# Cast weight units read and written in pieces of 1024 elements, laid out with gaps

### What is the reference?

```python
def reference(x, c, ada_w, ada_b, norm_gains, ...):
    c_act = jax.nn.silu(c)
    for i in range(DEPTH):
        mod = c_act @ ada_w[i] + ada_b[i]
        sh_m, sc_m, g_m, sh_f, sc_f, g_f = jnp.split(mod, N_ADA, axis=-1)
        h = modulate(rms_norm(x, norm_gains[i, 0]), sh_m, sc_m)
        if i % N_MIXERS == 0:
            h = short_conv_mixer(h, conv_w_in[j], conv_w[j], conv_w_out[j])
        else:
            h = chunked_rel_attention(h, attn_w_qkv[j], attn_rel_bias[j], attn_w_out[j])
        x = x + g_m[:, None, :] * rms_norm(h, norm_gains[i, 1])
        h = modulate(rms_norm(x, norm_gains[i, 2]), sh_f, sc_f)
        h = swiglu(h, ffn_w_gate_up[i], ffn_w_down[i])
        x = x + g_f[:, None, :] * rms_norm(h, norm_gains[i, 3])
    return x
```

### What does the change do?

Each row of a unit is held in DRAM as up to four pieces of 1024 float32 elements, each followed by 16 unused elements. Both kinds of cast name the pieces on the reading side, and view the writing side in pieces of 1024 bf16 elements (2 KB) as well; the written addresses stay as they were. The host fills the new layout.

```diff
+PIECE, GUARD = 1024, 16
...
-        self.wunits = self.dram_in("wunits", [len(UNITS), 128, KC * 512])
+        self.wunits = self.dram_in("wunits", [len(UNITS), 128, 4, PIECE + GUARD])
...
     def pool_program(self):
         e, w = self.nc.gpsimd, Waits(self.nc.gpsimd)
 
+        def pieces(ap):
+            return ap.rearrange("p (a b) -> p a b", b=PIECE)
+
...
-            e.dma_start(out=to, in_=self.wunits[UNIT_AT[name], :, 0:nk * width]).then_inc(
+            e.dma_start(out=pieces(to), in_=self.wunits[UNIT_AT[name], :, 0:nk * width // PIECE, 0:PIECE]).then_inc(
                 self.w_cast[s].sem, self.w_cast[s].add(key))
...
-            e.dma_start(out=self.wbf[i, :, 0:nk * width], in_=self.wunits[UNIT_AT[name], :, 0:nk * width]).then_inc(sem.sem, sem.add(name))
+            e.dma_start(out=pieces(self.wbf[i, :, 0:nk * width]), in_=self.wunits[UNIT_AT[name], :, 0:nk * width // PIECE, 0:PIECE]).then_inc(sem.sem, sem.add(name))
...
-    out = np.zeros((len(UNITS), 128, KC * 512), dtype=np.float32)
+    out = np.zeros((len(UNITS), 128, 4, PIECE + GUARD), dtype=np.float32)
...
-        out[UNIT_AT[name], :, :nk * width] = w.transpose(1, 0, 2).reshape(128, nk * width)
+        out[UNIT_AT[name], :, :nk * width // PIECE, :PIECE] = w.transpose(1, 0, 2).reshape(128, nk * width // PIECE, PIECE)
```

### Where does the old version spend its time?

The page is one execution under the profiler, slowest core; times in us unless marked ns, Lnnn a source line. Parts: engine busy times, 40 slices in busy tenths (PEclk is TensorE's granted clock), DMA queues, the critical chain, the costliest instruction groups (busy, mean ns, idle before and its releaser), DMA issues.

```text
span 2016.5 us, 30549 instructions; the slowest of 8 cores (1997.4 to 2016.5 us)
## 1 busy us (share of the span) xinstructions
PE 1878.8 (93%) x12224; PEld 938.0 (47%) x12224; DVE 970.8 (48%) x1884; ACT 814.8 (40%) x1575; POOL 180.6 (9%) x393
## 2 busy tenths in 40 slices
PE   0899999989989999999997999999999999999998
PEld 0444444434444444444453454555555554555443
DVE  0356666532423324321564444774567655875432
ACT  2345545322222222235453434555455545453411
POOL 2011112100101101000000001000100002000200
PEclk9999999989999999999998999999999999999999
DMA  9985977943898978945799265453484346532841
GB/s 204 178 184 147 187 178 166 199 105 95 162 185 209 168 206 153 202 175 205 140 173 221 100 214 211 159 172 107 154 292 177 110 169 237 207 130 100 277 184 61
DMA packets 69941, 348.15 MB, mean 173 GB/s; under 512 B 8772, under 2 KB 8774, under 8 KB 49224
## 3 DMA queue, kind: packets, MB, share of 16 engines
q1 hardware_dynamic: 59336, 269.65, 39.2%
q0 software_dynamic: 10464, 76.55, 26.2%
HBM read 367.67 MB, written 80.74 MB: 222 GB/s over the span
## 4 chain that ended last, share of the span: by engine, by line
PE 82%; DMA 11%; DVE 2%; ACT 2%; issue 1%; another core or an unknown queue 0%; SPq 0%; POOL 0%; DVEq 0%; ACTq 0%; POOLq 0%
PE ps L754 45%; PE ps L788 22%; DMA x<-wunits 8%; PE ps L809 3%; PE ps L833 3%; PE ps L845 3%; DMA slot<-wunits 2%; DMA bias<-bias_t 2%; PE ps L860 2%; ACT hT L948 1%; PE ps L747 1%; PE ps L716 1%; PE ps L835 1%; DVE z L1220 1%; DVE PT L1228 0%
## 5 line engine op out<-in xcount | busy, mean ns | idle before, releaser
L754 PE MATMUL ps<-hT,slot 128*128 128x512 bf16 x4704 | 1070.6, 383 | 17.1 <-ACT hT L948 9.8
L754 PEld LDWEIGHTS ps<-hT,slot 128*128 128x128 bf16 x4704 | 447.0, 99 | 545.4 <-issue 31.7
L788 PE MATMUL ps<-slot,act 128*128 128x512 bf16 x1904 | 441.1, 387 | 8.1 <-DVE act L1134 3.0
L1007 ACT ACTIVATE P<-z,stats 128x640 bf16<-128x640 f32 x256 | 212.0, 828 | 356.7 <-DVE stats L1220 300.4
L788 PEld LDWEIGHTS ps<-slot,act 128*128 128x128 bf16 x1904 | 183.3, 99 | 224.5 <-issue 20.3
L1189 DVE TENSOR_TENSOR tres<-ps,G 128x512 f32<-128x512 f32 x144 | 99.6, 692 | 291.8 <-ACT junk L978 256.0
L988 ACT ACTIVATE th<-ps 128x512 f32<-128x512 f32 x198 | 116.7, 589 | 303.4 <-PE ps L754 303.4
L1220 DVE CUSTOM_DVE_ANT_0 z<-ps,bias 128x640 f32<-128x640 f32 x256 | 209.3, 818 | 61.3 <-PE ps L833 22.4
L1141 DVE SCALAR_TENSOR_TENSOR th<-th,ps 128x512 f32<-128x512 f32 x198 | 135.8, 686 | 204.1 <-ACT th L988 203.9
L978 ACT ACTIVATE junk<-ps 128x512 bf16<-128x512 f32 x144 | 85.8, 596 | 254.2 <-PE ps L788 251.4
L1228 DVE COPY PT<-ps 128x640 bf16<-128x640 bf16 x256 | 124.7, 487 | 113.6 <-PE ps L845 113.2
(11 more groups left out here) (75 smaller groups left out, 1074.6 us busy)
## 6 DMA issues: line engine op xcount, KB each, us to landing
slot<-wbf SPq DMA_DIRECT2D x111, 1024.0 KB, 6.5
x<-x SPq DMA_DIRECT2D x141, 512.0 KB, 5.4
slot<-wunits POOLq DMA_DIRECT2D x29, 1024.0 KB, 23.8
wbf<-wunits POOLq DMA_DIRECT2D x23, 1024.0 KB, 16.8
bias<-bias_t SPq DMA_DIRECT2D x64, 320.0 KB, 4.5
wbf<-slot SPq DMA_DIRECT2D x15, 1024.0 KB, 49.6
x<-xa SPq DMA_DIRECT2D x28, 512.0 KB, 9.9
x<-wunits POOLq DMA_DIRECT2D x24, 512.0 KB, 13.3
```

Of the source, the lines that this page charges most:

```text
L754: ins = e.matmul(ps[:, bank, :], lhsT=W[:, kc, c0:c0 + 128], rhs=self.hT[:, kc, :], start=(kc == 0), stop=(kc == KC - 1))
L788: ins = e.matmul(ps[:, bank, :], lhsT=lhsT, rhs=W[:, j - j0, :], start=(j == 0), stop=(j == last - 1))
L1007: e.activation(out=self.P[:, i % 3, :], in_=self.z[:, i % 2, :], func=AF.Exp, bias=self.st(96 + i % 3), scale=-1.0, accum_out=self.st(104 ...
```

### How fast was the old version?

| what | value |
|---|---|
| time, median of 3 | 2026.08 us (2023.11 to 2312.13) |
| the profiled execution: time, span of its slowest core | 2018.27 us, 2016.5 us |
| PE busy | 1878.8 us, 93% |
| DVE, ACT, POOL busy | 48%, 40%, 9% |
| q0 (casts) | 10464 packets, 76.55 MB, 26.2% of 16 engines |
| q1 (issued by SyncE) | 59336 packets, 269.65 MB, 39.2% |
| `slot<-wunits`, 1024 KB, x29 | 23.8 us from issue to landing, median |
| `wbf<-wunits`, 1024 KB, x23 | 16.8 us |
| `slot<-wbf`, 1024 KB, x111 | 6.5 us |
| `bias<-bias_t`, 320 KB, x64 | 4.5 us |
| DMA share from 0 to 100 us | 0.93, then 1.02 |
| PE busy from 0 to 50 us | 3.29 us |
| PE busy in 1060 to 1080, 1080 to 1100 us | 14.17 us, 11.71 us |
| granted clock in 1080 to 1100 us | 0.59 |

### What happened to the run time?

Run time went up by 1.8%.

The change made the kernel slower: 2062.44 us median (2055.75 to 2191.16, 4 runs) against 2026.03 us (2023.11 to 2312.13, 4 runs), a ratio of 1.0177, 95% interval 1.0149 to 1.0204. The highest run of each is one in which a die ran at a lower clock; the ratio leaves such runs out. So it is slower, by 1.5 to 2.0%. The profiled execution of the kernel after took 2055.75 us, and the span of its slowest core was 2054.0 us (2016.5 before).

The account below looks back on a forecast made before the run. TensorE was busy 1878.8 of 2016.5 us, so only some 138 us of idle time could move; DMA engines bound two stretches. Terms -11 + 2 + 1, about -8 to -10 us from a usual 2024, gave 2015 us, range 1997 to 2036.

Parts of the forecast that it names:

- 0 to 3 us at the later modulation units: Where TensorE waits for casts of the second modulation matrix (25.3 us before): a smaller cast share adds 0 to 3 us.
- the sum -11 + 2 + 1: Bias load's gain of 8 to 14 us, 0 to 3 us lost at the start, 0 to 3 us at later modulation units.
- 0 to 3 us at the start: At the kernel's start, where TensorE waits 46.7 us for the first casts: a smaller cast share starts it 0 to 3 us later.
- The bias load: Around 1013 to 1087 us: attention bias lands in 10 to 20 us instead of 33.0, saving 8 to 14 us.
- The way to the other side: Saturated stretches up to 420 us, later waits: 15% more cast time per byte adds 6 and 15 us; 2045 us, no chance given.
- GpSimd's longer issue: On GpSimd, which issues the casts: its longer issue is hidden; no size given.

### Why was the prediction wrong?

**The main cause.** Each DMA engine takes one packet from each queue in turn, so the casts' small packets handed the engines to the 8 KB packets of SyncE's stores (weights of the first SwiGLU network, put away for its last tile), and the modulation units of layer 1, for which TensorE waits, came late. While both queues had work they began nearly equal numbers of packets before and after (117 and 113, then 320 and 322 in 10 us), so the smaller packets moved fewer bytes: over the stretch in which ten of the stores were issued the cast queue fell from 81 GB/s (7.34 MB in 91 us) to 67 (7.86 MB in 118 us). TensorE's wait for these units rose from 25.3 to 79.4 us. Two kinds of runs show the cause. With the stores cut away, the kernel with 2 KB cast packets took 2006.34 us and the one with the old casts 2008.14 us, where with the stores the change cost 1.8%; the stretch of the large loss, named below, was 10.7 us longer with the small packets and not 50.4. With the stores kept but put into 2 KB packets as well, that stretch came 21 us shorter than with the change.

**The step that failed** was the term "0 to 3 us at the later modulation units" of the sum -11 + 2 + 1. On the slowest core the three parts measured -25.4 us (behind the start of the value projection), +12.5 us (the start) and +50.4 us (between them). The trace of before had the signs: the first SwiGLU network's tiles kept the DMA engines 0.76 to 1.02 busy from 500 to 800 us, stores in 8 KB packets landed in 49.6 us there, and TensorE waited 25.3 us for those very units. I weighed the smaller share at the start, where the other queue had only a few megabytes to bring, and did not ask it again of the stretch where the other queue has 17 MB of stores to work off. The 50.4 us were lost in the stretch from the second modulation unit of layer 1 (at 415.8 us before) to the start of the value projection (898.9 us): TensorE waited for the units 61.1 us there instead of 14.4, and ran at a mean granted clock of 0.94 instead of 0.98. The loss comes through the order of the queue too: a DRAM cast that stands ahead of a modulation unit now needs 32 turns on each engine instead of 2. 30 more turns beside a store packet of 309 ns are 9.3 us by estimate; measured there, it lands after 34.3 us instead of 20.2. With small packets for the DRAM casts alone, the same stretch lost 46.6 us.

**The first 430 us.** I put 0 to 3 us at the start. TensorE waited 3.9 us longer for the first casts, and the second modulation unit of layer 1 came 12.5 us later in all, 8.5 us later in the pair of kernels without stores. With only the DRAM casts in small packets it came no later (412.7 us against 415.8), and with only the casts into SBUF in small packets 9.5 us later. So it belongs to the casts into SBUF. The fixed cost of small packets fits it, as these stretches are full: from 345 to 425 us casts moved 9.83 MB in 73.8% of the engines' time (10.4 GB/s each), and with the change 9.62 MB from 350 to 430 us in 81.3% (9.2 GB/s). The other queue moved less there, not more (4.77 MB against 5.44).

**The bias load.** I expected the load of the attention bias to land in 10 to 20 us instead of 33.0, and TensorE's stall behind the softmax to go. That held: 15.3 us, and the longest wait of that kind fell from 14.1 to 1.6 us. I gave it 8 to 14 us; what lies behind the start of the value projection became 25.4 us shorter on the slowest core and 19 on a typical one. The size was too small: on the slowest core TensorE won 14.1 us of that wait and 8.3 us of busy time for the same work, as before the granted clock fell to 0.59 in the 20 us behind the stall, and with the change it did not fall there. It is the same mechanism as the loss: there the small packets of the casts help, because TensorE waits for the other queue.

**The way to the other side.** I named a fixed cost of small packets, 15% more time a byte, and 2045 us. The time went that way and beyond, but mostly through the turns between the queues. For the casts into SBUF the cost is real and smaller: 688 ns for 8 KB in four packets against 624 in one, 10%. For the DRAM casts none shows: with small packets for them alone the casts held 25.3% of the engines' time, against 26.2% before. In the stretch with the large loss the cost can account for 13.5 us at most, by the shortest packets, and without the stores that stretch grew by 10.7 us.

**GpSimd's longer issue** was named as hidden. An issue took 780 ns instead of 613 (median, casts into SBUF), 15.8 us more of busy time in all, while the activations' wait for GpSimd's statistics went only from 13.6 to 14.4 us. That held.

Open: how the 10.7 us without the stores split between packet cost and turns beside the other loads, and whether the 26 us that small packets for the casts into SBUF alone cost in that stretch are turns only; the estimate of 0.2 us a unit for packet cost says mostly, but no run took the stores from that kernel. With the stores in 2 KB packets too, the stretch was still 29 us longer than before, and no run splits that either. Taking the stores away also takes 17 MB of traffic away; what speaks for the turns, and not only for a lighter load, are the packet counts and the run with small stores. A kernel with small packets for the DRAM casts of the attention alone, which would seek the gain without the loss, was not tried.

### What carries over to other kernels?

In this kernel the size of a packet set not only the cost of a transfer but its share against the other queue, since the turns went by packets. Before cutting or growing packets, list for each stretch both queues' packet sizes and which of them the compute engine waits for. What follows from the runs, though no kernel here tried it stretch by stretch: small packets for the queue nobody waits for, large ones for the queue that is waited for. And where an urgent transfer stands behind bulk ones in the same queue, it pays for their share as well as for its own.

### What did the runs show of the hardware that was not expected?

Packets were taken one for one even where they were 32 KB against 8 KB (18 to 18 in 5.9 us of the kernel before), so the queue with the larger packets got nearly four times the bytes (0.56 against 0.15 MB). The 32 KB cast packets took 4395 ns at the median, against 2431 at the shortest, so by an estimate from these times a packet of the bias load, 102 ns by itself, stands behind some 4 us of the other queue's work on every turn. A bias load has 8 of them on each engine, which makes 35 us; 33.0 was measured.

A cast packet that wrote 8 KB took 624 ns on an engine and a plain one 309; the cast reads twice the bytes. Per byte read the two are alike (16 KB in 624 ns, 8 KB in 309).

The Trainium skill, "DMA: Bandwidth & Descriptors", in the table at its top, gives 512 B as the least transfer for line rate. A cast into SBUF took 10% more time per byte in packets of 2 KB, four times that bound, than in packets of 8 KB (688 ns against 624), and the traces decide for this kernel.
